# Decode outputs of gated linear attention with the queries stationary, and a stacked low-rank gate product

### What is the reference?

```python
gk = jax.nn.log_sigmoid(((xn @ w_gk1) @ w_gk2 + b_gk)) / GLA_GATE_NORM     # w_gk1: 1024 x 16, w_gk2: 16 x 512
def gla_recurrent(q, k, v, gk, S0):                                        # per sample: S0 is 4 x 128 x 256
    def step(S, inp):
        qt, kt, vt, gt = inp
        S = jnp.exp(gt)[..., None] * S + kt[..., :, None] * vt[..., None, :]
        return S, jnp.einsum('bhk,bhkv->bhv', qt, S)
...
o = rmsnorm(o, gla_norm) * jax.nn.silu(g)
h = h + o @ w_out
```

### What does the change do?

The output of a sample was 8 f32 matmuls with a 128 x 128 tile of the state stationary, and the query, repeated over 104 columns, moving. Now it is 4, one for each head: the queries are stationary (8 columns, all zero but that of the sample, from a new tile `q_one`), the state of the head (256 columns) moves, and the output goes to PSUM rows 32h to 32h+7, summed over the 8 samples. At the end ScalarE copies these rows to SBUF, TensorE transposes them in two pieces, and ScalarE squares and copies the columns. VectorE builds `q_one`. In the low rank, the high and low parts of the 16 columns of weights stand side by side as 32 stationary columns: two matmuls for each tile of the input in place of three, with 32 rows out and the second weights stacked twice.

```diff
 CH = 68
 NCH = NPROMPT // CH
 SUB = 17
-SPREAD = 104
 NSUB = CH // SUB
 MID = SUB // 2
 NE = 8
...
 KST = 64 + NSAMP
+SROWS = 32 * (H - 1) + NSAMP
 V_NORM = [0, 8, 16, 24, 32]
...
         rowmask = region(NSAMP, rows=KST)
         egS = region(H, NSAMP)
         gk1 = region(DC, 16)
-        gk1_hi = rounded("gk1_hi", "work", at[0], DC, 16)
-        gk1_lo = rounded("gk1_lo", "work", at[0] + DC * 16, DC, 16)
-        at[0] += 2 * DC * 16
-        gk2 = work[0:16, ktok_at:ktok_at + H * P]
-        low = work[0:16, mark:mark + T]
+        gk1_both = rounded("gk1_both", "work", at[0], DC, 32)
+        gk1_hi, gk1_lo = gk1_both[:, :, 0:16], gk1_both[:, :, 16:32]
+        q_one = work[:, at[0]:at[0] + H * NSAMP * NSAMP].rearrange("p (h b) -> p h b", h=H)
+        at[0] += DC * 32
+        gk2 = work[0:32, ktok_at:ktok_at + H * P]
+        low = work[0:32, mark:mark + T]
         NSQ, NSUM = DC * (CH + NSAMP), H * (CH + NSAMP)
         osq, osum = ([nc.alloc_sbuf_tensor_at(f"{name}{n}", [P, size], F32,
                                               offset=where["ring"] + 4 * (ROLL + at_ + n * size)) for n in range(2)]
...
         def sq_chunk(c):
             v = osq[c % 2][:, 0:DC * CH] if c >= 0 else osq[0][:, DC * CH:NSQ]
             return v.rearrange("p (h c t) -> p h c t", h=H, c=VC)
+
+        so_rows = osq[1][0:SROWS, 0:DV]
         def sum_chunk(ap, c):
             v = ap[:, 0:H * CH] if c >= 0 else ap[:, H * CH:NSUM]
...
                 high_part(u // BODY, u % BODY, (up_done, u - back(u % BODY, BODY) + 1))
                 if n == 3:
                     act.wait_ge(l1_loaded, 3 * 16)
-                    nc.scalar.copy(gk1_hi[:, :, :], gk1)
+                    nc.scalar.copy(gk1_hi, gk1)
             N = ROUNDS * BODY
             u = FC + 3
             for k in range(DC):
...
                 g = gS[:, 4 * half:4 * half + 4, :]
                 nc.scalar.activation(g, g, ACT.Silu).then_inc(g_ready, 4)
             act.wait_ge(so_done, NSAMP)
-            nc.scalar.activation(sq_chunk(-1), pairs[2][:, 1, 0:DC * NSAMP].rearrange("p (b h c) -> p h c b", h=H, c=VC),
-                                 ACT.Square)
-            nc.scalar.copy(oT[:, :, NPROMPT:T],
-                           pairs[2][:, 1, 0:DC * NSAMP].rearrange("p (b a) -> p a b", a=DC)).then_inc(so_copied, 1)
+            nc.scalar.copy(so_rows, pairs[2][0:SROWS, 1, 0:DV]).then_inc(so_copied, 1)
             def values_as_rows(c):
                 act.wait_ge(vtr_done, c + 1)
...
                 last.then_inc(vtr_copied, 1)
             values_as_rows(0)
+            act.wait_ge(so_done, NSAMP + 1)
+            for x in range(VC):
+                o = banks[0][:, x * SROWS:x * SROWS + H * 32].rearrange("p (h b) -> p h b", h=H)[:, :, 0:NSAMP]
+                nc.scalar.activation(sq_chunk(-1)[:, :, x], o, ACT.Square)
+                last = nc.scalar.copy(o_chunk(oT, -1)[:, :, x], o)
+            last.then_inc(so_copied, 1)
+
             def root(out, src):
                 nc.scalar.activation(out, src, ACT.Sqrt, scale=1.0 / DV, bias=cst[:, C_EPS:C_EPS + 1]).then_inc(ostd_ready, 1)
...
                 v.tensor_tensor(silF[:, n % 3, :], pairs[n % SLOTS % 3][:, 0, 0:T], rstd[:, :], ALU.mult).then_inc(a_ready, 1)
                 dve.wait_ge(sil_done, n + 1)
                 if n == 4:
-                    v.tensor_tensor(gk1_lo[:, :, :], gk1, gk1_hi[:, :, :].bitcast(F32), ALU.subtract)
+                    v.tensor_tensor(gk1_lo, gk1, gk1_hi.bitcast(F32), ALU.subtract)
                 h = banks[n % 2][:, 0:T]
                 if n >= 2:
                     dve.wait_ge(h_lo_ready, n - 1)
...
             residual(DENSE_DOWN)
             scale(2)
             dve.wait_ge(gk_done, 1)
-            v.tensor_tensor(low, pairs[2][0:16, 0, 0:T], rstd[0:16, :], ALU.mult).then_inc(low_copied, 1)
+            v.tensor_tensor(low, pairs[2][0:32, 0, 0:T], rstd[0:32, :], ALU.mult).then_inc(low_copied, 1)
             def take(o):
                 dve.wait_ge(dense_done, DENSE_IN_O + o + 1)
...
             for o in range(7):
                 take(o)
+            link(v.memset(q_one, 0.0))
+            dve.wait_ge(q_copied, 4)
+            v.tensor_copy(q_one[:, :, 0:NSAMP * NSAMP:NSAMP + 1], qT[:, :, NPROMPT:T])
             dve.wait_ge(gl_ready, 1)
             v.memset(vst.bitcast(F32), 0.0)
             v.memset(kst.bitcast(F32), 0.0)
...
                 dve.wait_ge(o_copied, c + 1)
                 if c == 0:
                     dve.wait_ge(g_ready, 8)
-                    dve.wait_ge(so_copied, 1)
+                    dve.wait_ge(so_copied, 2)
                     gate_outputs(-1)
                 n = H * CH if c else NSUM
                 gate_outputs(c)
...
                     add_square(2, m - 1)
             def low_rank():
-                out = pairs[2][0:16, 0, 0:T]
+                out = pairs[2][0:32, 0, 0:T]
                 for k in range(DC):
-                    mm(out, gk1_hi[:, k, :], x_hi[:, k, :], start=(k == 0), stop=False)
-                    mm(out, gk1_hi[:, k, :], x_lo[:, k, :], start=False, stop=False)
-                    last = mm(out, gk1_lo[:, k, :], x_hi[:, k, :], start=False, stop=(k == DC - 1))
+                    mm(out, gk1_both[:, k, :], x_hi[:, k, :], start=(k == 0), stop=False)
+                    last = mm(out, gk1_both[:, k, :], x_lo[:, k, :], start=False, stop=(k == DC - 1))
                 last.then_inc(gk_done, 1)
             def gate_logits():
...
             def sample_output(b):
                 pe.wait_ge(samp_ready, b + 1)
-                for k in range(DC):
-                    q = qT[:, k // VC, NPROMPT + b:NPROMPT + b + 1]
-                    last = mm(pairs[2][:, 1, b * DC + k:b * DC + k + SPREAD],
-                              samp[:, b % NBUF, k // VC, (k % VC) * P:(k % VC + 1) * P],
-                              bc(q, [P, SPREAD]), start=True, stop=True)
+                for h in range(H):
+                    last = mm(pairs[2][32 * h:32 * h + NSAMP, 1, 0:DV], q_one[:, h, b * NSAMP:(b + 1) * NSAMP],
+                              samp[:, b % NBUF, h, :], start=(b == 0), stop=(b == NSAMP - 1))
+                last.then_inc(so_done, 1)
+
+            def sample_columns():
+                pe.wait_ge(so_copied, 1)
+                pe.wait_ge(q_copied, 24)
+                for x in range(VC):
+                    last = nc.tensor.transpose(banks[0][:, x * SROWS:(x + 1) * SROWS], so_rows[:, x * P:(x + 1) * P],
+                                               ident[0:SROWS, 0:SROWS])
                 last.then_inc(so_done, 1)
             for b in range(NSAMP):
...
             def state_update(c, heads=range(H)):
                 pe.wait_ge(ktr_copied, c + 1)
+                if c == 0:
+                    pe.wait_ge(so_copied, 2)
                 for h in heads:
                     last = mm(banks[h // 2][:, (h % 2) * DV:(h % 2 + 1) * DV], ketok[:, h * P:(h + 1) * P],
                               vtok[c % 2][:, h * DV:(h + 1) * DV], start=True, stop=True)
...
             key_rows(0)
             value_rows(0)
-            pe.wait_ge(so_copied, 1)
+            sample_columns()
             scores(0)
             pe.wait_ge(q_copied, 24)
             for c in range(NCH):
...
     ins["up"] = np.concatenate([a["moe_w1"][0], a["moe_w3"][0]], axis=2).reshape(NE * DC, P, 2 * EW)
     ins["down"] = a["moe_w2"][0].reshape(NE * EC, P, D)
     ins["gk1"] = a["w_gk1"][0].reshape(DC, P, 16).transpose(1, 0, 2)
-    ins["gk2"] = a["w_gk2"][0]
+    ins["gk2"] = np.tile(a["w_gk2"][0], (2, 1))
     ins["router"] = a["w_router"][0].reshape(DC, P, NE).transpose(1, 0, 2)
     ins["sgla"] = a["state_gla"][0].transpose(2, 0, 1, 3)
     outs = [("yT", (P, DC, TM)), ("poolp", (P, NG, PAST)), ("pools", (P, NG, NSAMP, PAST)),
```

### What does the profiler show before the change?

One profiled execution on the slowest core, in us unless ns is written; L12 is line 12 of the kernel. 1 busy time (PEld: TensorE's weight loads), 2 busy tenths in 40 slices (PEclk: granted clock), 3 DMA queues, 4 the chain that ended last, 5 costly groups with the idle time before them and its releaser, 6 DMA issues.

```text
span 859.8 us, 12612 instructions
## 1 busy us (share of the span) xinstructions
PE 826.8 (96%) x5143; PEld 750.9 (87%) x5143; DVE 510.3 (59%) x786; ACT 444.9 (52%) x652; POOL 227.4 (26%) x77
## 2 busy tenths in 40 slices
PE   7899999999999999998999999999999999999996
PEld 5798789999999999898997878778888988988975
DVE  6999533222121111249763654578699698888985
ACT  4657635444444443554622233356677478477663
POOL 4000025776875965856420000000000000000000
PEclk9996899999999999999999999999999999999998
DMA  9519026444535534636276002388799789879801
GB/s 370 127 50 63 8 98 252 152 142 171 207 114 196 197 112 182 229 139 216 80 267 265 1 27 92 124 309 311 246 356 353 249 298 350 307 245 366 289 1 52
DMA packets 39755, 163.62 MB, mean 190 GB/s; under 512 B 12616, under 2 KB 13912, under 8 KB 32144
## 3 DMA queue, kind: packets, MB, share of 16 engines
q1 hardware_dynamic: 31184, 152.19, 49.8%
q0 software_dynamic: 2528, 9.06, 2.9%
q10 hardware_dynamic: 5984, 1.54, 2.4%
HBM read 156.56 MB, written 6.22 MB: 189 GB/s over the span
## 4 chain that ended last, share of the span: by engine, by line
PE 58%; issue 12%; DVE 12%; POOL 12%; ACT 4%; DMA 2%; POOLq 0%; SPq 0%; DVEq 0%; ACTq 0%
POOL w_lo L555 12%; PE pair L1692 6%; PE pair L2113 6%; PE pair L2108 5%; PE pair L2109 5%; PE pair L1660 4%; PE pair L1662 4%; PE pair L1661 4%; PE pair L2154 3%; PE pair L2158 3%; PE pair L2155 3%; DVE m_lo L1024 2%; PE pair L2091 2%; PE pair L2174 2%; PE pair L1949 2%
## 5 line engine op out<-in xcount | busy, mean ns | idle before, releaser
L555 POOL TENSOR_TENSOR w_lo<-ring,w_hi 128x2048 fp32r<-128x2048 f32 x45 | 206.8, 4602 | 131.2 <-ACT w_hi L731 131.2
L1024 DVE TENSOR_TENSOR m_lo<-ring,m_hi 128x1792 fp32r<-128x1792 f32 (+1 forms) x120 | 195.1, 1646 | 38.4 <-ACT m_hi L860 37.0
L860 ACT CAST m_hi<-ring 128x1792 fp32r<-128x1792 f32 (+1 forms) x120 | 166.1, 1396 | 76.0 <-PE pair L2113 56.0
L1660 PE MATMUL pair<-x_hi,w_hi 128*128 128x280 f32 x544 | 161.4, 297 | 3.5 <-DVE work L1292 2.9
L1662 PE MATMUL pair<-x_hi,w_lo 128*128 128x280 f32 x544 | 159.7, 294 | 0.0
L1661 PE MATMUL pair<-x_lo,w_hi 128*128 128x280 f32 x544 | 159.6, 293 | 0.0
L731 ACT CAST w_hi<-ring 128x2048 fp32r<-128x2048 f32 x45 | 85.8, 1906 | 70.8 <-PE pair L1662 70.8
L1660 PEld LDWEIGHTS pair<-x_hi,w_hi 128*128 128x128 f32 x544 | 103.7, 191 | 5.2 <-DVE work L1292 3.3
L1661 PEld LDWEIGHTS pair<-x_lo,w_hi 128*128 128x128 f32 x544 | 103.6, 191 | 0.1
L1662 PEld LDWEIGHTS pair<-x_hi,w_lo 128*128 128x128 f32 x544 | 103.4, 190 | 0.0
L2108 PE MATMUL pair<-m_hi,xg_hi 128*128 128x448 f32 x256 | 95.1, 372 | 0.9 <-ACT xg_lo L895 0.9
(11 more groups left out here) (367 smaller groups left out, 1390.8 us busy)
## 6 DMA issues: line engine op xcount, KB each, us to landing
ring<-in_main SPq DMA_DIRECT2D x58, 1024.0 KB, 4.9
ring<-in_up SPq DMA_DIRECT2D x64, 896.0 KB, 5.0
ring<-in_down SPq DMA_DIRECT2D x56, 512.0 KB, 5.0
work<-in_sgla POOLq DMA_DIRECT2D x8, 512.0 KB, 5.8
out_glas<-work POOLq DMA_DIRECT2D x8, 512.0 KB, 3.8
xT<-in_xT SPq DMA_DIRECT2D x1, 1120.0 KB, 5.2
out_yT<-xn ACTq DMA_DIRECT2D x4, 132.0 KB, 1.8
out_yT<-xn SPq DMA_DIRECT2D x4, 132.0 KB, 1.8
```

The lines of the kernel that those rows point to most:

```text
L555: nc.gpsimd.tensor_tensor(w_lo[i % 3][:, :, :], ring[:, i % RAW, :].rearrange("p (t m) -> p t m", m=P), w_hi[i % 3][:, :, :].bitcast(F32), ...
L860: nc.scalar.copy(m_hi[n % NHI][:, 0:size], ringf[:, at_:at_ + size]).then_inc(hi_ready, 1)
L1024: v.tensor_tensor(m_lo[:, at_:at_ + size], ringf[:, at_:at_ + size], m_hi[n % NHI][:, 0:size].bitcast(F32), ALU.subtract).then_inc(lo_read ...
L1660: mm(out, wh, hi, start=start, stop=False)
```

### What were the times without the change?

| | |
|---|---|
| time, median of 3 runs | 866.89 us (862.33 to 867.42) |
| profiled execution | 861.63 us, span 859.8 us |
| TensorE matmul, busy | 826.8 us (96%), 5143 instructions |
| TensorE weight load, busy | 750.9 us (87%) |
| VectorE / ScalarE / GpSimd, busy | 510.3 us (59%) / 444.9 us (52%) / 227.4 us (26%) |
| mean granted TensorE clock | 0.977 of full speed |
| moved by DMA | 163.62 MB, mean 190 GB/s |

### What happened to the run time?

The kernel needs nearly the same time, 0.41% more.

| | before | changed |
|---|---|---|
| time, median of 20 runs each | 864.1 us (862.25 to 867.42) | 868.08 us (865.08 to 871.75) |
| ratio to before, 95% interval | | 1.0041 [1.003, 1.0053] |
| profiled execution, its span | 861.63, 859.8 us | 869.29, 867.4 us |
| mean granted TensorE clock | 0.977 | 0.964 |

The change made the kernel slower by 0.41%, some 3.5 us. The forecast of 864 us was counted from the first three runs of the kernel before (median 866.89 us); over 20 runs its median is 864.1 us. The two profiled executions lie 7.6 us apart, about twice as much as the medians; the traces show where the time goes, the ratios how much it is.

The account below looks back on a forecast made before the run. It took the chain to pass between TensorE, VectorE's gate work and the state buffers' round, with TensorE busy nearly throughout. Terms -1.0 + 0.5 - 2.5 + 0.3 = -2.7 us, from 866.89 us, gave likeliest 864 us, range 857 to 869.

Parts of the forecast that it names:

- Outputs 1.3 us shorter each: Decode outputs on TensorE: 0.45 us in place of 1.76 per sample if column groups run side by side, 10.5 us over eight.
- Most of that is spent waiting for states: Outputs wait for state loads 3, 6 and 7, the last two landing near 449 and 451 us; 2.5 us counted as saved.
- the unlikely other side: At the outputs: groups run one after another, new state waits drop the clock for a few microseconds, 869 us; no separate chance.
- VectorE's new memset and copy: On VectorE's part of the chain: clearing 256 columns and copying 32 values adds about 0.5 us.
- The low rank, 1.0 us less: Low rank on TensorE: a third less of 24 matmuls started in 2.9 us, about 1.0 us saved.

### Why was the prediction wrong?

The main cause: the shorter outputs left TensorE idle while it waited for the decode states, the granted clock fell to its lower level, and unchanged work behind it ran slower. The changed kernel took 868.08 us against 864.1 (ratio 1.0041). With idle matmuls put into those waits, and nothing else changed, the clock stayed at 1.00 from 430 to 500 us and the kernel took 863.19 us, beside 865.58 for the kernel before on that chip (ratio 0.998). So the waits cost 0.61%, some 5 us. The other way round, the kernel before with three quarters of its output matmuls left out became slower: 866.92 us beside 866.02 (ratio 1.0023).

- Outputs 1.3 us shorter each if the four column groups run side by side: right. The 8 instructions of a sample's output start at 422.90 us and the next work at 423.44, 0.54 us in place of the 1.76 us that 16 took before, and well under the 1.76 us that 8 such instructions would take one after another. The Trainium skill, "TensorEngine Tiling (Array Packing)", Key Properties, says that different tiles can execute weight loads and matmuls in parallel; this trace agrees, with 0.54 us.
- Most of that is spent waiting for states: right, and more so than forecast. Of some 10 us taken off TensorE, 2.5 us were to reach the end, with the last state loaded near 451 us. In the changed kernel it landed at 453.89 us (its load starts at 449.21 us and takes 4.68), and the last outputs end at 456.67 us against 456.01 before, so none of it was kept. With the idle matmuls they end at 454.96 us, and the whole change is then worth 0.2% (0.998), some 1.7 us, where the sum gave 2.7.
- The step that failed: the fall of the clock was put down as the unlikely other side, and tied to groups that run one after another. The groups ran side by side, and it was that which made the waits. The forecast had named waits of some 4 us; here the clock fell behind a wait of 3.16 us, and behind waits of 1.61 and 2.08 us close together. Its sum held the waits as time that is not won, and charged nothing for what they do to the work behind them, which was some 5 us. In the profiled executions three unchanged pieces behind the waits, value rows and scores, grew by 3.6 us, and had their old length again with the idle matmuls. The 869 us named for that other side were some 2 us above the 866.89 us that the forecast started from; the change itself was 4.0 us, from 864.1. That the time came out near 869 is in part luck.
- The Trainium skill, "TensorE: Matmul & The Clock Gate", section "HAM oscillation — how this bites in real kernels", tells of this form: short bursts of matmuls with waits for data between them, so that the next burst starts at the lower rate. The trace agrees: the outputs behind the 3.16 us wait took 1.04 us, and 0.62 us once the wait was filled.
- VectorE's new memset and copy, about 0.5 us: too small. The copy of 32 values took 2.88 us, because GpSimd's subtraction was under way. Moved to where GpSimd had none, it took 0.21 us, and the kernel 866.96 us (ratio 1.0019); with the clock held, the move changed nothing (0.9981 beside 0.998). So it isn't the main cause.
- The low rank, 1.0 us less: TensorE saved 0.8 us (16 matmuls started in 2.1 us, 24 in 2.9), but alone it made no measurable difference (ratio 1.0005 [0.9988, 1.0021]; a gain of 1.0 us would be at the edge of that).

What stays open: the clock also fell between 466 and 474 us, behind a wait of only 0.83 us that the kernel before has as well at full clock. With the idle matmuls ahead it stayed at 1.00 there too; why is not shown. It fell between 500 and 520 us as well (0.91), where the output projection took 9.05 us in place of 7.36; the idle matmuls did not mend that (9.04 us), and its cause was not looked for.

### What carries over to other kernels?

Before work is taken off TensorE, see what TensorE does next: where it then waits for a transfer or another engine, the saved time is not merely lost, it may cost more in the work behind it, as it did here. A forecast should put a price on each new wait, from unchanged pieces of the same trace at either level of the clock. Where such a wait can't be removed, matmuls whose results are not used, sized a little under the wait, can keep the clock and the gain; here they took the kernel from 0.41% slower to 0.2% faster.

### What did the runs show of the hardware?

The same wait does not lower TensorE's clock in every execution. The changed kernel waits 2.23 us and then 2.76 us for VectorE ahead of 399 us, and so does the kernel with the idle matmuls, which come later; up to there the two have the same instructions. The matmul behind the second wait, of the changed kernel and then of the other:

```profile
399.09 0.60 PE L1670 MATMUL pair<-x_hi,w_hi 128*128 128x280 f32 x1 [2.76 <-DVE work L1299]
```

```profile
400.65 0.40 PE L1671 MATMUL pair<-x_hi,w_hi 128*128 128x280 f32 x1 [2.76 <-DVE work L1300]
```

The granted clock from 400 to 404 us is 0.50 in the first and 1.00 in the second. One trace can't tell what such a wait costs on average; the medians can.

A VectorE instruction on SBUF can be held for as long as GpSimd's runs. In the changed kernel GpSimd subtracts from 374.32 to 378.93 us and from 380.47 to 385.07 us (start and duration below), and VectorE's copy and a tiny add end with it:

```profile
374.32 4.61 POOL L558 TENSOR_TENSOR w_lo<-ring,w_hi 128x2048 fp32r<-128x2048 f32 x1 [5.49 <-ACT w_hi L734]
380.47 4.60 POOL L558 TENSOR_TENSOR w_lo<-ring,w_hi 128x2048 fp32r<-128x2048 f32 x1 [1.54 <-ACT w_hi L734]
```

```profile
376.10 2.88 DVE L1306 COPY work<-work 128x32 f32<-128x32 f32 x1
...
380.62 4.46 DVE L1311 TENSOR_TENSOR work<-work,cst 72x8 f32<-72x8 f32 x1
```

The copy ends at 378.98 us, the add of 8 columns at 385.08. In the kernel before, an add of that size (line 1300) took 1.60 us, up to the end of the subtraction there. Not every instruction is held: just ahead of it, a memset under the same subtraction took 0.91 us, as long as in the changed kernel, where GpSimd is idle. The Trainium skill, "SBUF — State Buffer", section "SBUF: two separate sides", calls the port pair that VectorE and GpSimd share an exclusive lock: GpSimd's instruction, or a VectorE instruction in a two-port mode (an f32 copy within SBUF) or with two inputs in SBUF, has it from start to end if it came first. The trace agrees, with 2.88 us against 0.21 for the same copy. VectorE's delay here cost nothing in the end that can be measured: with the copy moved to where GpSimd is idle and the idle matmuls in place, the kernel took 862.77 us (ratio 0.9981), and 863.19 (0.998) with the idle matmuls alone.
